# First stage of a one-launch decoder layer: where the squares of x are summed, where the own norm is applied, and how the first loads are cut

## Chip, cores, metric

One Trainium2 chip. The kernel runs on all 8 cores as one launch; each core computes 64 of the 512 output rows (16 from each quarter of the sequence) and exchanges nothing with the others. Every core computes the keys for all 512 rows itself. The metric is the device time of the slowest core in microseconds.

## The reference, cut to what matters

```python
h = rms_norm(x, norm_mix)                 # x (512, 2048)
z = h @ w_in                              # keys, queries, gates, mLSTM inputs, merge gates
att = diff_attention(...); hm = mlstm(...)
y = sigmoid(ga) * (att @ w_attn_br) + sigmoid(gm) * (hm @ w_mlstm_br)
x = x + y @ w_out
x = x + cross_attention(rms_norm(x), rms_norm(mem)) @ w_co
x = x + square(relu(rms_norm(x) @ w_up)) @ w_down
out = rms_norm(x)
# rms_norm(x, g) = x * rsqrt(mean(x * x, -1) + 1e-6) * g
```

All in float32. The change concerns the first `rms_norm` and the first product with `w_in`.

## The kernel before

All work is one list of steps, built by `Plan.build` (L252); every engine walks the same list and runs its part of each step, so the list is the order of each engine's queue. Weights come as 256 units of 1 MB through a ring of slots (`w_stream`, issued by SyncE in order, L598 to L644). Six slots are there from the start; others open when a stage has done with its memory (`LATER`, L57). SyncE issues a unit as soon as the slot's last reader is done, and waits in order for it.

The first stage, for x transposed (features on partitions, 16 tiles of 128 features by 512 tokens, in four chunks of 1 MB called `x_raw`):

- `x_in(c)`: ScalarE makes `xg_hi`, x times the gain, rounded to the matmul's short float (L1047); VectorE makes `xg_lo`, the remainder (L1268). Four tiles of 128x512 for each chunk; `xg_ready` counts chunks.
- `split(g)`: the key weights are cut in the same manner, two tiles of 128x256 at a time (group g): ScalarE `w_hi` (L1069), VectorE `ring_low` (L1341). ScalarE may be four groups ahead of TensorE.
- `key(b, u, group)`: TensorE multiplies a group: 12 matmuls of 512 columns, three for each pair of tiles (hi by hi, hi by lo, lo by hi; L803 to L805). Eight groups make a block of two 128-row keys; there are six blocks, and each group of block 0 waits for its chunk of x and its split.
- `x_sq(c)`: ScalarE squares a chunk into `x_sq` (L1060). GpSimd sums the squares over the chunk's four tiles and over the chunks, in 11 adds (L659 to L666), and TensorE sums over partitions (`x_sums`, L763, amid the gates). VectorE and ScalarE make `rs_bc`, 1/rms of every token (L1281, L1079, L1283), with which key results are scaled at `key_out` (L1352); `x_rs` transposes it (L770).
- `own_sq`, `own_norm`: the same for this core's own 64 tokens and the 12 that the convolution needs before them (`x_ext`, 76 columns): squares (ScalarE L1030), reduction and gain (VectorE L1238, L1242), sum over partitions (TensorE L722, between key groups 5 and 6), then `h_ext` is multiplied by 1/rms (L1249). VectorE also clears `q_maps` there (L1240).
- `gates(q)`: 32 matmuls for the mLSTM gates (L783).
- `own(n, i)`: projection n of the own tokens, unit i (L739, L742). Its last unit is evicted by ScalarE to `part` (L1090) and transposed back by TensorE (`fold`). Projections 0 to 6 read `h_ext`.

Behind this come projections and key blocks 1 to 5 in turn, the scores, the products of weights with x and the value weights (`x_nat` loads wait for the last key block, L615), then branches, output, cross attention and the MLP, whose weights are most of the stream. GpSimd's and SyncE's programs are written out apart from the list.

Of the kernel before, what the change touches and what calls it, by code (L numbers as in the profile page):

```python
# [32 lines left out]
P = 128  # L33
# [14 lines left out]
EPS = 1e-6  # L48
# [8 lines left out]
LATER = {"x_sq1": 1, "mweight1": 3, "keys": 3, "w_split": 1, "mix3": 1, "mix7": 1, "mix11": 1, "mix15": 1, "memory": 1,  # L57
         "branches": 2, "x1": 1, "cmix": 1}
PASSING = {"x_sq1": 1, "mweight1": 2, "w_split": 1}
# [49 lines left out]
class Plan:  # L109
# [121 lines left out]
    def keys(self, b, through, before={}):  # L231
# [3 lines left out]
        for u in range(2):  # L235
            unit = self.unit("w_in", 8 * u, 8, col, 256)
            for group in range(8 // GROUP):
                g = b * GROUPS + u * (8 // GROUP) + group
                self.split(min(g + AHEAD, (through + 1) * GROUPS - 1))
                for step in before.get(g % GROUPS, ()):  # L240
                    self.add(*step)
# [158 lines left out]
def hybrid_layer(nc, w_stream, w_gates, params, lam_rows, tables, x_own, x_all, x_rows, mem_all, out):  # L400
# [12 lines left out]
    def region(size):  # L413
# [9 lines left out]
    ident, fold_eye, ones = place("ident", [P, P]), place("fold_eye", [P, TOK]), place("ones", [P, P])  # L423
    select = place("select", [P, 4, P])
# [10 lines left out]
    var_ext, rs_ext = place("var_ext", [P, EXT]), place("rs_ext", [P, EXT])  # L435
# [32 lines left out]
    x_part = part  # L468
# [10 lines left out]
    x_sq = [place(f"x_sq{b}", [P, 4, SEQ], start) for b, start in enumerate((rs, r3 + 9 * KB))]  # L479
# [23 lines left out]
    ring_low += [place(f"ring_low{EARLY + s}", [P, UNIT], start, F32R) for s, start in enumerate(late[:LATER["x_sq1"] + LATER["mweight1"]])]  # L503
# [13 lines left out]
    x_loaded = [sem(f"x_loaded{c}") for c in range(4)]  # L517
    nat_loaded = [sem(f"nat_loaded{c}") for c in range(4)]
# [70 lines left out]
    with nc.Block() as block:  # L589

        @block.sync
        def _(sp):
# [4 lines left out]
            load(vec[:], params, vec_loaded)  # L597
            for u in range(len(PLAN.units)):  # L598

                for c in {0: (0,), 1: (1,), 2: (2, 3)}.get(u, ()):  # L600
                    if c == 2:
                        load(x_ext[:].rearrange("p k t -> p (k t)"), x_own, own_loaded)
                    load(x_raw[c][:].rearrange("p k t -> p (k t)"), x_all[c], x_loaded[c])
                if u == 2:
                    load(wif_raw[:].rearrange("p k g -> p (k g)"), w_gates, wif_loaded)
                    col = 0
                    for tile, width in ((dist, SEQ), (ident, P), (fold_eye, TOK), (ones, P)):
                        load(tile[:], tables[:, col:col + width], tables_loaded)
                        col += width
                    load(select[:].rearrange("p s t -> p (s t)"), tables[:, col:col + 4 * P], tables_loaded)  # L610
# [42 lines left out]
        def _(pool):  # L653
# [3 lines left out]
            for c in range(4):  # L657
                pool.wait_ge(x_sq_ready, c + 1)
                nc.gpsimd.tensor_tensor(x_sq[c % 2][:, 0:2, :], x_sq[c % 2][:, 0:2, :], x_sq[c % 2][:, 2:4, :], ALU.add).then_inc(pool_step, 1)  # L659
                pool.wait_ge(pool_step, max(2 * c, 1))  # L660
                ins = nc.gpsimd.tensor_tensor(x_part[c % 2][:], x_sq[c % 2][:, 0, :], x_sq[c % 2][:, 1, :], ALU.add)
                if c:

                    ins.then_inc(pool_step, 1)
                    pool.wait_ge(pool_step, 2 * c + 1)
                    ins = nc.gpsimd.tensor_tensor(x_part[c % 2][:], x_part[0][:], x_part[1][:], ALU.add)  # L666
                ins.then_inc(x_part_ready, 1)
# [12 lines left out]
        def _(pe):  # L680
# [970 lines left out]
```

## Time and profile before

| | us |
|---|---|
| median of two runs | 950.13 (932.74 and 967.53) |
| profiled execution | 934.54 |
| its span, first to last instruction, slowest core | 932.8 |
| the cores' spans | 924.5 to 932.8 |
| TensorE matmul busy in the span | 793.5 (85%) |
| VectorE, ScalarE, GpSimd busy | 190.3, 138.2, 38.1 |
| moved by DMA | 281.56 MB, 302 GB/s over the span |

The profile is of core 1, one execution. Times in it count from the span's start. "L803" is line 803 of the kernel; PE is TensorE's matmul, PEld its weight load, DVE VectorE, ACT ScalarE, POOL GpSimd, SP SyncE. Matmuls overlap, so each record is longer than the distance to the next.

### The profile page before, as it was taken

The page shows a single profiled execution, that of the slowest core. Times are in us where ns is not written, and L with a number is a line of the kernel's source. Part 1 is how long each engine was busy: PE and PEld are TensorE (multiplying, and loading weights), DVE is VectorE, ACT ScalarE, POOL GpSimd, SP SyncE. Part 2 cuts the span into 40 slices and gives each one's busy share as a digit, 9 for nine tenths or more (in the row PEclk, how much of TensorE's full clock was granted, in tenths as well). Part 3 has the DMA queues.
Part 4 walks back from the last instruction along what each step waited for, and adds up shares of the span by engine and source line. Part 5 has one row for each costly group of instructions (what it writes and reads, how often), then busy time and mean ns, then how long its engine had stood idle before and what let it go on. Part 6 is the DMA issues. An engine that isn't in the chain of part 4 may idle for free.

```text
span 932.8 us, 8330 instructions; the slowest of 8 cores (924.5 to 932.8 us)
## 1 busy us (share of the span) xinstructions
PE 793.5 (85%) x3574; PEld 397.9 (43%) x3574; DVE 190.3 (20%) x318; ACT 138.2 (15%) x228; POOL 38.1 (4%) x20
## 2 busy tenths in 40 slices
PE   4599999999999999999999999998666666666665
PEld 3467464565665788635553543332111211121111
DVE  3953542313222322240000111100000000000001
ACT  5514230313131322220000101000000000000000
POOL 2700000000000000050000000000000000000000
PEclk9799899989999999998888899888999999999998
DMA  9925685999495999999999999999999999999993
GB/s 287 319 91 165 190 278 171 332 312 331 161 316 168 330 344 345 319 344 347 340 337 341 337 344 339 339 340 344 339 339 337 344 342 339 341 342 341 339 338 124
DMA packets 39924, 281.56 MB, mean 302 GB/s; under 512 B 4560, under 2 KB 5200, under 8 KB 5840
## 3 DMA queue, kind: packets, MB, share of 16 engines
q1 hardware_dynamic: 39600, 278.94, 88.6%
q10 hardware_dynamic: 288, 2.10, 0.6%
q8 instruction: 28, 0.46, 0.2%
q14 instruction: 8, 0.07, 0.0%
HBM read 280.50 MB, written 0.52 MB: 301 GB/s over the span
## 4 chain that ended last, share of the span: by engine, by line
PE 56%; DMA 37%; DVE 4%; issue 1%; ACT 1%; SPq 0%; DVEq 0%
DMA ring<-w_stream 35%; PE acc L742 20%; PE key L803 5%; PE key L804 4%; PE key L805 4%; PE key L950 4%; PE key L966 3%; PE fold L900 3%; DMA x_raw<-x_all 2%; DVE xg_lo L1268 2%; PE acc L739 1%; PE aux L881 1%; PE aux L880 1%; PE aux L882 1%; PE fold L757 1%; PE aux L859 1%
## 5 line engine op out<-in xcount | busy, mean ns | idle before, releaser
L742 PE MATMUL acc<-ring,hid 128*64 128x512 f32 x512 | 126.1, 618 | 67.6 <-DMA ring<-w_stream 65.4
L742 PE MATMUL acc<-ring,normT 128*64 128x512 f32 (+1 forms) x576 | 136.8, 624 | 28.6 <-DMA ring<-w_stream 28.6
L803 PE MATMUL key<-xg_hi,w_hi 128*128 128x512 f32 x192 | 83.5, 435 | 26.3 <-DVE ring_low L1341 26.3
L742 PEld LDWEIGHTS acc<-ring,hid 128*64 128x64 f32 x512 | 32.6, 139 | 159.3 <-DMA ring<-w_stream 114.6
L742 PE MATMUL acc<-ring,h_ext 128*64 128x512 f32 x384 | 92.4, 620 | 0.0
L742 PEld LDWEIGHTS acc<-ring,normT 128*64 128x64 f32 x576 | 41.8, 147 | 117.5 <-issue 71.1
L1090 ACT ACTIVATE part<-acc 128x512 f32<-128x512 f32 (+2 forms) x26 | 15.2, 586 | 456.1 <-PE acc L742 448.3
L804 PE MATMUL key<-xg_lo,w_hi 128*128 128x512 f32 x192 | 81.1, 422 | 0.0
L805 PE MATMUL key<-xg_hi,ring_low 128*128 128x512 f32 x192 | 81.1, 422 | 0.0
L803 PEld LDWEIGHTS key<-xg_hi,w_hi 128*128 128x128 f32 x192 | 40.3, 210 | 40.3 <-DVE ring_low L1341 25.1
L742 PEld LDWEIGHTS acc<-ring,h_ext 128*64 128x64 f32 x384 | 25.7, 140 | 51.2 <-issue 50.3
L804 PEld LDWEIGHTS key<-xg_lo,w_hi 128*128 128x128 f32 x192 | 40.4, 211 | 8.6 <-issue 0.3
L805 PEld LDWEIGHTS key<-xg_hi,ring_low 128*128 128x128 f32 x192 | 40.1, 209 | 8.9
L1341 DVE TENSOR_TENSOR ring_low<-ring,w_hi 128x512 fp32r<-128x512 f32 x48 | 31.6, 687 | 45.1 <-ACT w_hi L1069 45.0
L1321 DVE TENSOR_TENSOR yT<-fold,x2T 128x512 f32<-128x512 f32 x2 | 1.4, 691 | 193.3 <-PE fold L757 193.3
L1069 ACT ACTIVATE w_hi<-ring 128x512 fp32r<-128x512 f32 x48 | 28.3, 624 | 54.9 <-PE key L805 48.4
L1333 DVE TENSOR_TENSOR relu<-relu,rs_own 128x512 f32<-128x512 f32 x8 | 5.5, 692 | 151.4 <-ACT relu L1106 151.4
L742 PE MATMUL acc<-ring,yT 128*64 128x512 f32 x128 | 32.5, 664 | 1.6 <-issue 1.6
L950 PE MATMUL key<-memg,ring 128*128 128x256 f32 x128 | 33.0, 423 | 0.0
L966 PE MATMUL key<-ring,memg 128*128 128x512 f32 x64 | 31.0, 640 | 0.0
L900 PE MATMUL fold<-ring,mixed 128*64 128x128 f32 (+1 forms) x384 | 30.9, 312 | 0.0
L950 PEld LDWEIGHTS key<-memg,ring 128*128 128x128 f32 x128 | 26.8, 212 | 7.7 <-issue 3.4
(215 smaller groups left out, 678.5 us busy)
## 6 DMA issues: line engine op xcount, KB each, us to landing
ring<-w_stream SPq DMA_DIRECT2D x256, 1024.0 KB, 28.7
x_raw<-x_all SPq DMA_DIRECT2D x4, 1024.0 KB, 15.7
x_nat<-x_rows SPq DMA_DIRECT2D x4, 1024.0 KB, 16.3
memg<-mem_all ACTq DMA_DIRECT2D x2, 1024.0 KB, 15.7
x_ext<-x_own SPq DMA_DIRECT2D x1, 608.0 KB, 16.9
out<-normT SPq DMA_DIRECT2D x2, 256.0 KB, 2.1
dist<-tables SPq DMA_DIRECT2D x1, 256.0 KB, 19.4
select<-tables SPq DMA_DIRECT2D x1, 256.0 KB, 17.3
```

What stands on the lines that cost most here:

```text
L739: ins = nc.tensor.matmul(bank[acc][0:EXT, :], src[:, k, :], w, start=k == 0, stop=k == nk - 1)
L742: ins = nc.tensor.matmul(bank[acc][e * TOK:(e + 1) * TOK, 0:half], src[:, k, :], w[:, e * half:(e + 1) * half], start=k == 0, stop=k == nk ...
L803: nc.tensor.matmul(bank[f"key{m}"][:], hi, xg_hi[:, k, :], start=k == 0, stop=False)
L804: nc.tensor.matmul(bank[f"key{m}"][:], hi, xg_lo[:, k, :], start=False, stop=False)
L805: ins = nc.tensor.matmul(bank[f"key{m}"][:], lo, xg_hi[:, k, :], start=False, stop=k == KD - 1)
L900: ins = nc.tensor.matmul(bank[name][e * TOK:(e + 1) * TOK, p * width:(p + 1) * width], mixed[k % 4][:, first + h, :], weights(unit)[:, at_ ...
L950: ins = nc.tensor.matmul(bank[f"key{m}"][:, 0:MEM], weights(unit)[:, j * 256 + m * P:j * 256 + (m + 1) * P], memg[:, k, :], start=k == 0, ...
L966: ins = nc.tensor.matmul(bank[f"key{m}"][:], memg[:, k, m * P:(m + 1) * P], weights(unit)[:, j * BLK:(j + 1) * BLK], start=k == 0, stop=k ...
L1069: nc.scalar.activation(w_hi[g % (AHEAD + 1)][:], raw[:, place_of], ACT.Copy).then_inc(split_hi, 1)
L1090: nc.scalar.activation(part[n % 2][0:rows, 0:cols], bank[acc][0:rows, 0:cols], ACT.Copy).then_inc(used[acc], 1)
L1268: ins = stt(out=xg_lo[:, 4 * c + k, :], in0=x_raw[c][:, k, :], scalar=column(V_MIX + 4 * c + k), in1=xg_hi[:, 4 * c + k, :].bitcast(F32), ...
L1341: tt(low[:, place_of], raw[:, place_of], w_hi[g % (AHEAD + 1)][:].bitcast(F32), ALU.subtract).then_inc(split_lo, 1)
```

## The change

- The steps of x and of the first weights come in halves: `x_in(c, half)` is two tiles. `xg_ready` counts tiles, and a key group waits for its own two. The order of the list is x_in of a chunk's halves, then that chunk's two splits, with squares of chunks 0 and 1 and a first add set between, and the rest of the squares and of the own norm behind all eight splits.
- SyncE's first loads: x chunk 0's first half, params, first half of unit 0, the other halves, chunks 1 and 2, then unit 1, chunk 3, `x_own`, gate weights, two loads of tables where there were five, lam, unit 2.
- ScalarE squares `x_raw` in place. VectorE adds chunks 0 and 1, 2 and 3, both sums, then halves that (three adds of 2048 columns, one of 1024); TensorE sums the last two tiles over partitions with two matmuls, behind the gates. GpSimd's 11 adds go; it clears `q_maps` in VectorE's place. Slot 6 opens with the first add (`x_sum0`), where it opened with `x_sq1`.
- `own_norm` stands behind `key_out` of block 0. Three matmuls with the token sums as the weight give one number for each row of a projection; its 1/rms (`rs_rows`) is the scale with which ScalarE evicts projections 0 to 6. `h_ext` keeps the gain alone.
- `x_rs` is the second of the steps that are laid between projection 0's units; it was the sixth.
- ScalarE does one tiny Copy before all else.

```diff
-        for c in range(2):
-            self.add("x_in", c)
-            self.split(2 * c + 1)
-        for c in range(2):
-            self.add("x_sq", c)
-        self.add("x_in", 2)
-        self.split(5)
+        for g in range(GROUPS):
+            c, half = divmod(g, 2)
+            self.add("x_in", c, half)
+            if g == 5:
+                self.add("x_sq", 1)
+            if half:
+                self.split(g)
+            if g == 1:
+                self.add("x_sq", 0)
+            if g == 5:
+                self.add("x_sum", 0)
+        self.add("x_sq", 2)
         self.add("own_sq")
-        self.add("x_in", 3)
-        for c in range(2, 4):
-            self.add("x_sq", c)
-        self.keys(0, 0, {GROUPS - 2: [("own_norm",)]})
+        self.add("x_sq", 3)
+        for part in range(1, 4):
+            self.add("x_sum", part)
+        self.keys(0, 0)
         for q in range(4):
             self.add("gates", q)
-            if q == 1:
-                self.add("x_sums")
+        self.add("x_sums")
         self.add("key_out", 0)
-        self.later += [("lam",), ("conv", 0), ("conv", 1), ("silu", 0), ("silu", 1), ("x_rs",), ("gate_sum",)]
+        self.add("own_norm")
+        self.later += [("lam",), ("x_rs",), None, ("conv", 0), ("conv", 1), ("silu", 0), ("silu", 1), ("gate_sum",)]
...
-            load(vec[:], params, vec_loaded)
...
+                if u == 0:
+                    load_x(0, 0, 2)
+                    load(vec[:], params, vec_loaded)
+                    load(ring[0][:, 0:UNIT // 2], w_stream[0, :, 0:UNIT // 2], w_early)
+                    load_x(0, 2, 4)
+                    load(ring[0][:, UNIT // 2:], w_stream[0, :, UNIT // 2:], w_loaded[0])
+                    load_x(1)
+                    load_x(2)
+                    continue
                 if u == 2:
+                    load_x(3)
+                    load(x_ext[:].rearrange("p k t -> p (k t)"), x_own, own_loaded)
                     load(wif_raw[:].rearrange("p k g -> p (k g)"), w_gates, wif_loaded)
...
+                    load(dist[:], tables[:, 0:SEQ], tables_loaded)
+                    load(masks[:], tables[:, SEQ:], tables_loaded)
...
-                elif freed == "x_sq1":
-                    sp.wait_ge(xg_ready, 2)
-                    sp.wait_ge(x_sq_ready, 2)
+                elif freed == "x_sum0":
+                    sp.wait_ge(x_summed, 1)
...
-            for c in range(4):
-                pool.wait_ge(x_sq_ready, c + 1)
...
+            pool.wait_ge(own_ss, 1)
+            nc.gpsimd.memset(q_maps[:], 0.0).then_inc(maps_cleared, 1)
...
-                    pe.wait_ge(tables_loaded, 16 * 5)
                     pe.wait_ge(own_ss, 1)
-                    nc.tensor.matmul(bank["aux0"][:, 0:EXT], ones[:], ss_ext[:], start=True, stop=True).then_inc(full["aux0"], 1)
+                    for e in range(2):
+                        nc.tensor.matmul(bank["aux0"][e * TOK:(e + 1) * TOK, 0:1], ss_ext[:, 0:TOK], ones[:, 0:1], start=True, stop=True)
+                    nc.tensor.matmul(bank["aux0"][0:EXT, 1:2], ss_ext[:], ones[:, 0:1], start=True, stop=True).then_inc(full["aux0"], 1)
...
-                    pe.wait_ge(x_part_ready, 4)
-                    nc.tensor.matmul(bank["fold1"][:], ones[:], x_part[3 % 2][:], start=True, stop=True).then_inc(full["fold1"], 1)
+                    pe.wait_ge(tables_loaded, 16 * 2)
+                    pe.wait_ge(x_summed, 4)
+                    for k in range(2):
+                        ins = nc.tensor.matmul(bank["fold1"][:], ones[:], x_raw[0][:, k, :], start=k == 0, stop=k == 1)
+                    ins.then_inc(full["fold1"], 1)
...
-                        pe.wait_ge(xg_ready, k // 4 + 1)
+                        pe.wait_ge(xg_ready, k + 1)
...
+            act.wait_ge(cleared, 1)
+            nc.scalar.activation(a_ss[0:TOK, 0:1], logf_rows[:, 0:1], ACT.Copy)
...
-                    if c >= 2:
-                        act.wait_ge(x_part_ready, c - 1)
-                    nc.scalar.activation(x_sq[c % 2][:], x_raw[c][:], ACT.Square).then_inc(x_sq_ready, 1)
+                    act.wait_ge(xg_ready, 4 * c + 4)
+                    nc.scalar.activation(x_raw[c][:], x_raw[c][:], ACT.Square).then_inc(x_sq_ready, 1)
...
+                    root = 1.0
+                    if n < FIRST["abr"]:
+                        act.wait_ge(own_rs, 1)
+                        root = rs_rows[0:rows, 1:2] if OWN[n][0] == "mq" else rs_rows[:, 0:1]
...
-                    tt(h_ext[:], h_ext[:], down_tiles(rs_ext[:], KD), ALU.mult).then_inc(h_ready, 1)
+                    nc.vector.reciprocal(rs_rows[:, 0:1], rs_rows[:, 0:1])
+                    nc.vector.reciprocal(rs_rows[0:EXT, 1:2], rs_rows[0:EXT, 1:2]).then_inc(own_rs, 1)
...
+                elif step == "x_sum":
+
+                    (part_of,) = numbers
+                    if part_of == 0:
+                        dve.wait_ge(x_sq_ready, 2)
+                        tt(x_raw[0][:], x_raw[0][:], x_raw[1][:], ALU.add).then_inc(x_summed, 1)
```

## Rows read from the trace of the kernel before

**Rows 1.** The page, its first line.

```profile
span 932.8 us, 8330 instructions; the slowest of 8 cores (924.5 to 932.8 us)
```

**Rows 2.** By stretch: length; PE, PEld, DVE, ACT, POOL busy; clock; DMA share; GB/s.

```profile
13.35:16.50 3.15, 3.15 (x8) 2.49 (x9) 1.80 (x3) 2.00 (x4) 0.00 (x0) 1.00 1.02 317
...
21.82:26.70 4.88, 4.88 (x19) 3.70 (x17) 2.59 (x2) 3.34 (x6) 4.72 (x4) 0.81 1.00 315
26.70:31.31 4.61, 0.00 (x1) 0.00 (x1) 4.61 (x5) 4.61 (x9) 2.66 (x2) 0.73 1.02 351
31.31:36.60 5.29, 5.29 (x13) 4.13 (x14) 5.01 (x4) 5.27 (x5) 3.82 (x2) 0.50 1.02 321
...
39.88:46.43 6.55, 0.00 (x1) 0.00 (x1) 6.55 (x7) 0.00 (x0) 5.52 (x3) 0.80 0.88 308
46.43:50.75 4.32, 4.32 (x11) 3.41 (x12) 2.75 (x4) 0.27 (x1) 0.00 (x0) 0.52 0.04 15
50.75:62.23 11.48, 11.48 (x49) 8.23 (x48) 2.82 (x2) 1.92 (x2) 0.00 (x0) 1.00 0.25 91
62.23:101.46 39.23, 39.23 (x146) 25.75 (x144) 19.31 (x36) 13.78 (x19) 0.00 (x0) 0.94 0.40 134
101.46:118.88 17.42, 15.67 (x66) 4.88 (x65) 11.04 (x28) 4.45 (x10) 0.00 (x0) 0.88 0.92 273
118.88:291.20 172.32, 171.73 (x718) 105.34 (x720) 49.41 (x101) 36.38 (x60) 0.00 (x0) 0.93 0.78 259
...
310.00:600.00 290.00, 282.38 (x1502) 162.12 (x1498) 53.78 (x86) 39.57 (x78) 14.22 (x3) 0.91 1.00 340
```

**Rows 3.** The chain of waits that ended last: start us, us, what.

```profile
36.67 7.77 DVE xg_lo L1268 x4
...
105.34 11.90 DMA ring<-w_stream
...
653.52 99.72 DMA ring<-w_stream x3
```

**Rows 4.** SyncE's waits, 40 to 292 us: total us, times, longest.

```profile
SPq L644 <- PE key L805: 152.3, 11, 26.4
SPq L644 <- PE acc L742: 69.6, 35, 2.8
```

**Rows 5.** ScalarE in order of time: start us, us, instruction, idle before and releaser.

```profile
7.82 1.28 ACT L1047 ACT_TABLE_LOAD   x1 [7.82 <-DMA x_raw<-x_all]
...
11.90 1.15 ACT L1069 ACTIVATE w_hi<-ring 128x512 fp32r<-128x512 f32 x2 [0.23 <-DMA ring<-w_stream]
14.50 2.56 ACT L1047 ACTIVATE xg_hi<-x_raw,vec 128x512 fp32r<-128x512 f32 x4 [1.44 <-DMA x_raw<-x_all]
...
18.01 3.70 ACT L1060 ACTIVATE x_sq<-x_raw 128x2048 f32<-128x2048 f32 x2
23.36 2.57 ACT L1047 ACTIVATE xg_hi<-x_raw,vec 128x512 fp32r<-128x512 f32 x4 [1.65 <-DMA x_raw<-x_all]
```

**Rows 6.** VectorE in order of time.

```profile
9.96 2.74 DVE L1268 SCALAR_TENSOR_TENSOR xg_lo<-x_raw,vec,xg_hi 128x512 fp32r<-128x512 f32 x4 [9.96 <-ACT xg_hi L1047]
...
31.78 2.38 DVE L1238 TENSOR_REDUCE ss_ext<-sq_ext 128x76 f32<-128x1216 f32 x1
...
35.27 1.36 DVE L1242 TENSOR_TENSOR h_ext<-x_ext,vec 128x1216 f32<-128x1216 f32 x1
...
60.10 3.35 DVE L1283 RECIPROCAL rs_bc<-rs_bc 128x512 f32<-128x512 f32 x1 [0.70 <-ACT rs_bc L1079]
```

**Rows 7.** GpSimd in order of time; one of its 11 adds of squares.

```profile
32.70 2.39 POOL L659 TENSOR_TENSOR x_sq<-x_sq 128x1024 f32<-128x1024 f32 x1 [3.26 <-ACT x_sq L1060]
```

**Rows 8.** TensorE in order of time.

```profile
57.65 1.02 PE L763 MATMUL fold<-part,ones 128*128 128x512 f32 x2
...
62.23 14.02 PE L739 MATMUL acc<-ring,h_ext 128*76 128x512 f32 x32
...
86.23 0.95 PE L770 MATMUL aux<-ident,rs_bc 128*128 128x1 f32 x8
```

More of the change, by code:

```diff
@@ L229, in own, with keys @@
                 self.unfolded = n
-    def keys(self, b, through, before={}):
+    def keys(self, b, through):
         col = C_MK + 256 * b if b < 2 else C_K + 256 * (b - 2)
@@ L239, in keys @@
                 self.split(min(g + AHEAD, (through + 1) * GROUPS - 1))
-                for step in before.get(g % GROUPS, ()):
-                    self.add(*step)
                 self.add("key", b, u, group, unit=unit)
@@ L502, in hybrid_layer @@
     ring += [place(f"ring{EARLY + s}", [P, UNIT], start) for s, start in enumerate(late)]
-    ring_low += [place(f"ring_low{EARLY + s}", [P, UNIT], start, F32R) for s, start in enumerate(late[:LATER["x_sq1"] + LATER["mweight1"]])]
+    ring_low += [place(f"ring_low{EARLY + s}", [P, UNIT], start, F32R) for s, start in enumerate(late[:LATER["x_sum0"] + LATER["mweight1"]])]
     assert cursor[0] <= nc.sbuf_usable_end, cursor[0]
@@ L595, in load, with load_x @@
                 sp.dma_start(dst, src).then_inc(done, 16)
-            load(vec[:], params, vec_loaded)
+            def load_x(c, first=0, end=4):
+                done = x_early if end == 2 else x_loaded[c]
+                load(x_raw[c][:, first:end, :].rearrange("p k t -> p (k t)"), x_all[c][:, first * SEQ:end * SEQ], done)
             for u in range(len(PLAN.units)):
[L600 to L603, printed above, removed]
+                if u == 0:
[7 more added lines that the diff above has]
+                    continue
                 if u == 2:
+                    load_x(3)
+                    load(x_ext[:].rearrange("p k t -> p (k t)"), x_own, own_loaded)
                     load(wif_raw[:].rearrange("p k g -> p (k g)"), w_gates, wif_loaded)
[L606 to L610, printed above, removed]
+                    load(dist[:], tables[:, 0:SEQ], tables_loaded)
+                    load(masks[:], tables[:, SEQ:], tables_loaded)
                     load(lam_in[:].rearrange("p a d -> p (a d)"), lam_rows, lam_loaded)
@@ L1065, in _ @@
                     slot, _, turn = PLAN.slots[key_units[g]]
-                    act.wait_ge(w_loaded[slot], 16 * turn)
+                    if g < GROUPS // 4:
+                        act.wait_ge(w_early, 16)
+                    else:
+                        act.wait_ge(w_loaded[slot], 16 * turn)
                     group_read(act, g)
@@ L1089, in _ @@
                     cols = BLK if OWN[n][0] == "mq" else OWN[n][5] // 2
-                    nc.scalar.activation(part[n % 2][0:rows, 0:cols], bank[acc][0:rows, 0:cols], ACT.Copy).then_inc(used[acc], 1)
+                    root = 1.0
+                    if n < FIRST["abr"]:
+                        act.wait_ge(own_rs, 1)
+                        root = rs_rows[0:rows, 1:2] if OWN[n][0] == "mq" else rs_rows[:, 0:1]
+                    nc.scalar.activation(part[n % 2][0:rows, 0:cols], bank[acc][0:rows, 0:cols], ACT.Copy, scale=root).then_inc(used[acc], 1)
                 elif step == "fold":
@@ L1262, in _ @@
                 elif step == "x_in":
-                    (c,) = numbers
-                    if c == 0:
+                    c, half = numbers
+                    if (c, half) == (0, 0):
                         dve.wait_ge(vec_loaded, 16)
-                    for k in range(4):
+                    for k in range(2 * half, 2 * half + 2):
                         dve.wait_ge(xg_hi_ready, 4 * c + k + 1)
-                        ins = stt(out=xg_lo[:, 4 * c + k, :], in0=x_raw[c][:, k, :], scalar=column(V_MIX + 4 * c + k),
-                                  in1=xg_hi[:, 4 * c + k, :].bitcast(F32), op0=ALU.mult, op1=ALU.subtract)
-                    ins.then_inc(xg_ready, 1)
-                    if c == 3:
+                        stt(out=xg_lo[:, 4 * c + k, :], in0=x_raw[c][:, k, :], scalar=column(V_MIX + 4 * c + k),
+                                  in1=xg_hi[:, 4 * c + k, :].bitcast(F32), op0=ALU.mult, op1=ALU.subtract).then_inc(xg_ready, 1)
+                    if (c, half) == (3, 1):
                         dve.wait_ge(wif_hi, 1)
```

67 lines of the change are left out of this document (34 added, 33 removed).

## The prediction

> **What bounds the kernel now.** I read the page first, then the busy time by stretch, the chain of waits, SyncE's waits, and last the instructions of the first 62 us engine by engine. The profiled execution took 934.5 us, 1.8 us more than its span [rows 1]; the sum below is made against it. The median of the two runs shown is 950.1 us, but they lie far apart (932.7 and 967.5), and the profiled execution agrees with the lower; I forecast for executions like these two.
>
> The kernel has two halves with different limits. From 310 us on the weight stream is back to back: DMA share 1.00 at 340 GB/s [rows 2], and the chain ends in single links of DMA nearly 100 us long [rows 3]. No engine work saved there would count. But when the stream becomes continuous is set by TensorE. Between 40 and 292 us SyncE waited 152 us for a key block and 70 us for a projection to give back weight slots [rows 4], and the DMA share is 0.40 from 62 to 101 us and 0.78 from 119 to 291 us, while TensorE is busy for 171.7 of 172.3 us [rows 2]. So the part before 291 us is TensorE's, and a microsecond that TensorE gains in the first stage moves the end by about as much, as long as the stream has slack to follow: idle DMA time from 46.4 to 101.5 us is 4.32 x 0.96 + 11.48 x 0.75 + 39.23 x 0.60 = 36 us.
>
> In that stage TensorE stands still three times: before the first matmul (13.35 us), for 4.61 us from 26.70, and for 6.55 us from 39.88 [rows 2]. What ends late before the two inner stalls is VectorE's xg_lo: ahead of the second, four of them take 7.77 us [rows 3], against 2.74 us for four when GpSimd is quiet [rows 6]. GpSimd is then adding squares [rows 7]. After each stall TensorE runs at the lower of its two clocks, 1.2 GHz: granted 0.50 for 5.29 us and 0.52 for 4.32 us [rows 2].
>
> **The change, step by step.** *First matmul.* Today x chunk 0 lands at 7.8 us, a table load of 1.28 us follows it, four xg_hi of 0.64 us each, and the weights land at 11.9 [rows 5]. In the new order the first half of x is issued first, then params, half the weights, the second half of x. Chunk 0 lands at 7.8 us and the 1 MB behind it 4.1 us later; so half a chunk is worth 2 us, and the first half should be there by about 5.6 us. The second ends where 1.5 MB are through, halfway between the two landings, 9.8 us, and 0.4 less since params no longer go first: 9.4. The early Copy moves the table load ahead of the data; even if it stayed behind, it would end before 9.4 and cost nothing. Then two xg_hi (1.3 us) and a split (0.58) follow on ScalarE; VectorE's last xg_lo ends at 11.5 and ring_low, as long as an xg_lo (0.69), gives the first matmul at 12.2. Gain 1.15 us; bounds 0 (halves land as late as wholes) and 2.0 (second half at 8.5).
>
> The Trainium skill ("DMA: Bandwidth & Descriptors", Rules for kernel authors) speaks against this: at least 1 MiB per transfer. From its measured table (64 KB 0.95 us, 1 MB 6.15 us) a half would take 3.4 us, 0.65 us lost for each pair, an estimate from that page; the gain below would then be some 1.3 us less. No transfer of 512 KB stands in the rows.
>
> *Groups 2 and 3.* Chunk 1 has the same bytes ahead of it as before (14.5 us [rows 5]). The square of chunk 0 (1.85 us) is done in ScalarE's wait for it. xg_hi 14.2 to 16.8, splits to 18.0, ring_low of group 2 ready at 18.2. TensorE, from 12.2, has done groups 0 and 1 at 19.2 (7 slow matmuls as now, in 3.15 us [rows 2], then 0.226 us each, see below). No stall.
>
> *Groups 4 and 5.* Chunk 2 now comes ahead of weights 1 and of x_own: at the stream's 3.1 us per MB about 17.3 us against 23.4 [rows 5]. ScalarE is by then the later one: xg_hi 18.0 to 20.5, square of chunk 1 to 22.4, splits to 23.5; weights 1 land at 20.4. ring_low at 23.6, TensorE is there at 24.7 to 25.3. This step takes away the 4.61 us.
>
> *Groups 6 and 7.* VectorE now makes the first add of 2048 columns here. Nearest row: 1216 columns in 1.36 us [rows 6], so 2.2 us; the strided reduction, 2.38 us for 1216, gives the upper bound, 4.0. At 2.2 it runs 24.3 to 26.5, four xg_lo to 29.3, the gate split to 29.7, ring_low 6 at 30.3. Chunk 3 lands at 23.5, so ScalarE is ahead. TensorE ends group 5 at 30.8 (all at 0.23) to 31.5. No stall, with 0.5 to 1.2 us to spare; at the upper bound ring_low 6 comes at 32.1, a stall of 0.6 to 1.3 us. This takes away the 6.55 us. It rests on xg_lo staying at 0.69 us, which the eleven GpSimd adds going away should bring. Of the new GpSimd work, clearing q_maps, the rows show no case beside VectorE: by the nearest row it could stretch an instruction from 0.69 to 1.9 us, but it runs after 33 us, when TensorE waits for none of VectorE's. By the Trainium skill ("SBUF — State Buffer", Who interferes with whom) a GpSimd instruction that only writes does not contend with a VectorE instruction that reads two inputs; by that it costs nothing.
>
> *Cold restarts and clock.* By the gates' end TensorE does 8 x 12 key matmuls and 32 for the gates, 128. Today 13 and 11 records stand in the slow stretches; those stretches end inside a matmul or two, so some 11 and 9 of the 24 and 56 matmuls behind the stalls are slow, at 0.226 us each 5.1 us less. (0.226: 47 matmuls in 11.48 less 0.86 us, granted 1.00 [rows 2].) In the new order only the first 7 are slow, 3.15 us as today. Longer work without a break may lower the grant: from 21.82 to 26.70 us it was 0.81 and matmuls came every 0.26 us. I let half of the 121 others go so (bounds none and all): 121 x 0.226 + 60 x 0.034 = 29.4 us. The gates end at 12.2 + 3.15 + 29.4 = 44.75 us; without stalls that is all there is ahead of them.
>
> *Given back.* The sums take two fp32 matmuls where there was one, at 0.86 us [rows 8], 1.7. own_norm becomes three tiny fp32 matmuls behind them; at 0.1 us a record [rows 8], 0.6.
>
> *What is queued behind the moved steps.* The squares of chunks 2 and 3, x_own's square, its reduction (2.38), h_ext (1.36) and three adds (2.2, 2.2, 1.1) run behind group 7's split: ScalarE to 33, VectorE to 40.4. TensorE asks for the sums after the gates, at about 44.75, and for h_ext after them; 4 us of cover, and each us beyond it costs one. x_own, behind weights 1 and chunk 3, lands at 26, used at 30. x_rs now stands behind the second unit of projection 0, 9.4 us after the gates; it needs the sums' chain: both sums matmuls 1.7, a reciprocal 3.35 [rows 6], the passes over 512 columns before and after it, four at 0.7 like an xg_lo, own variance 0.4; ready at 8.3. Cover 1 us. The scaling at eviction waits for own_rs, ready 9.6 us after the gates; the first eviction comes at 16. Two convolutions move behind the next splits, which have more cover then. SyncE's wait for slot 6 goes to the first add, 26.5; behind it stand only loads that the second key block reads, at 62 us and later. Fewer table loads and the dropped h_ext scaling save only work off the path: nothing.
>
> *Sum.* Projection 0 starts at 44.75 + 1.7 + 0.6 = 47.1 us; today it starts at 62.23 [rows 8]. Gain 15.1 us (start 1.15, stalls 11.16, slow matmuls 5.1, less 2.3 for clock, sums and own_norm), and 934.5 - 15.1 = **919.4 us**. With the start and the clock at their good ends 0.85 and 2.05 us more: 916.5. At the bad ends (no early start 1.15, the late add with a new cold start 1.3 + 2, all at 0.26 2.05, 1 for x_rs): 7.6 us left, 927.
>
> **Rivals.** *A wait takes the place of the stalls.* Chunk 3 or weights 1 land 3 us later than I think, since each is moved and small loads are slow, or VectorE's add holds back the last xg_lo: TensorE stands 4 us ahead of group 6 and restarts at 1.2 GHz (2 us). For it: the cover is 1 us and VectorE would be busy without a break from 23 to 40 us. Against: ScalarE paces chunks 1 to 3, not the landings. 919.4 + 6 = 925.4.
>
> *The stream hides it.* The end is DMA's; were the stream already the limit before 291 us, nothing would move: 934.5. For it: 0.92 of the DMA from 101 to 119 us, and TensorE lost 1.75 us there to a landing [rows 2]. Against: that load is not issued before TensorE frees its slot at 105 [rows 3], and the 36 idle us above are more than twice the gain.
>
> *Slower: the clock.* Without the stalls' rest the granted clock of the TensorE-bound stretch to 291 us could fall from 0.93 [rows 2]. The 229 us from 62 scale with it: the whole 15.1 us are lost at 0.93 / (1 + 15.1 / 229) = 0.872, and below that it ends slower; at 0.84, 919.4 + 24.5 = 944. For it: 310 to 600 us shows 0.91. Against: 50.75 to 62.23 us at 1.00 just behind a busy stretch.
>
> *More than the sum.* The stall at 117 us (1.75, and some 1.4 of slow matmuls as behind the others) closes too, as the weights get a longer run: 18.2, and with the full clock 20.3: 914.
>
> **Numbers.** Forecast 0.66 (916 to 927), a new wait 0.15, hidden 0.05, clock 0.04, more 0.10. The range 913 to 930 leaves out the hidden case, the clock and a little of each end. A measurement of this kernel tells about 2% (18.7 us) from no change; only the fourth rival passes that on the fast side (0.10), and half of the clock's on the other (0.02).
>
> **What would show it.** First matmul near 12.2 us; xg_lo never over 0.8 us; no idle of TensorE over 1 us between 12 and 100 us and one slow stretch only; gates ended by 45 us against 62.2; the second unit of projection 0 followed by x_rs without a stall; the last key block ended at about 276 against 291 us, and the stream full from there. A stall before group 6, a grant under 0.88 from 62 to 291 us, or an end of the keys that moves without the kernel's end would make me wrong.

## Result and profile after

The changed kernel takes 924.16 us (median of eleven runs, 922.0 to 925.7) against 934.2 for the kernel before (median of eight, 931.7 to 938.1); the ratio is 0.9889, 95% interval 0.9871 to 0.9906, so about 10.4 us less. That is no difference by 2%, and it lies in the forecast's range, but two thirds of the 15.1 us that the sum gave. Runs in which some cores were held to a lower clock are left out of every time here; of three experiments (`e2_params_first`, `e3_quiet_pool`, `e9_halves_contiguous`) that leaves one run each, and for the last two the table's means are over the four cores that kept their clock (2 to 5, and 0, 1, 4 and 5).

The profiled execution took 924.87 us. The first lines of its page:

```profile
span 923.0 us, 8338 instructions; the slowest of 8 cores (916.1 to 923.0 us)
## 1 busy us (share of the span) xinstructions
PE 797.3 (86%) x3580; PEld 398.3 (43%) x3580; DVE 185.9 (20%) x322; ACT 139.2 (15%) x230; POOL 17.3 (2%) x10
```

Its busy time by stretch, core 0, with the columns of [rows 2]:

```profile
15.02:21.08 6.06, 6.06 (x14) 4.77 (x15) 4.57 (x8) 5.68 (x9) 0.00 (x0) 1.00 1.00 329
21.08:24.60 3.52, 3.52 (x17) 2.82 (x16) 2.66 (x4) 3.52 (x5) 0.00 (x0) 1.00 0.99 320
24.60:45.32 20.72, 20.72 (x81) 16.89 (x79) 17.07 (x16) 11.10 (x15) 0.95 (x1) 0.81 1.00 315
45.32:49.98 4.66, 4.66 (x21) 3.34 (x20) 0.00 (x0) 0.00 (x0) 0.00 (x0) 0.99 1.00 367
...
52.16:91.40 39.24, 39.24 (x145) 25.78 (x145) 20.30 (x39) 16.06 (x23) 0.00 (x0) 0.93 0.38 135
91.40:110.00 18.60, 18.60 (x76) 7.05 (x75) 13.24 (x30) 5.71 (x11) 0.00 (x0) 0.87 0.88 282
110.00:279.30 169.30, 169.01 (x711) 103.09 (x711) 47.79 (x98) 35.57 (x57) 0.00 (x0) 0.94 0.79 261
310.00:600.00 290.00, 282.99 (x1462) 156.16 (x1464) 49.19 (x79) 35.44 (x69) 14.23 (x3) 0.90 1.00 339
```

PE is busy for the whole length of every stretch shown from 15.02 to 110 us: the two stalls of 4.61 and 6.55 us [rows 2] are gone, and so is the one of 1.75 us at 117 (of the other cores only core 0 had one there, 0.97 us). From 310 us the stream is full, 339 GB/s, as it was. What is left to read is the start and the pace. TensorE in order of time, core 0:

```profile
15.02 0.80 PE L806 MATMUL key<-xg_hi,w_hi 128*128 128x512 f32 x1 [15.02 <-DVE ring_low L1370]
...
20.30 0.63 PE L806 MATMUL key<-xg_hi,w_hi 128*128 128x512 f32 x1
20.73 0.51 PE L807 MATMUL key<-xg_lo,w_hi 128*128 128x512 f32 x1
21.08 0.40 PE L808 MATMUL key<-xg_hi,ring_low 128*128 128x512 f32 x1
21.31 0.40 PE L806 MATMUL key<-xg_hi,w_hi 128*128 128x512 f32 x1
...
49.98 1.88 PE L765 MATMUL fold<-x_raw,masks 128*128 128x512 f32 x4
...
52.16 7.07 PE L739 MATMUL acc<-ring,h_ext 128*76 128x512 f32 x16
59.07 0.95 PE L773 MATMUL aux<-masks,rs_bc 128*128 128x1 f32 x8
```

The first matmul starts at 15.02 us, not earlier than before but later. Fourteen matmuls follow 0.43 us apart, the pace at which 13 records fill 5.29 us at 0.50 granted [rows 2] (here the granted clock's column reads 1.00, as it does at the start of the kernel before), then some 15 come 0.23 apart, some 79 at 0.26 with 0.81 granted, and the last 20 at 0.23 again. The sums take 2.18 us from 49.98 with own_norm, projection 0 starts at 52.16 (62.23 in [rows 8]), and `x_rs` at 59.07 waits for nothing. ScalarE on the same core shows why the start is late:

```profile
0.75 1.28 ACT L1029 ACT_TABLE_LOAD   x1 [0.75 <-PEq L1673]
...
6.00 1.33 ACT L1056 ACTIVATE xg_hi<-x_raw,vec 128x512 fp32r<-128x512 f32 x2 [3.75 <-DMA vec<-params]
12.19 1.33 ACT L1056 ACTIVATE xg_hi<-x_raw,vec 128x512 fp32r<-128x512 f32 x2 [4.86 <-DMA x_raw<-x_all]
13.43 1.13 ACT L1080 ACTIVATE w_hi<-ring 128x512 fp32r<-128x512 f32 x2
```

The table load is out of the way, but ScalarE stands 4.86 us for x's second half, at 12.19 us; a whole chunk landed at 7.82 [rows 5]. And VectorE's `xg_lo`, all sixteen (shortest, median and longest in ns), with the first add behind it in order of time:

```profile
L1281 DVE SCALAR_TENSOR_TENSOR xg_lo<-x_raw,vec,xg_hi x16: 742/745/752, 6.8 to 30.6; 128x512 fp32r<-128x512 f32 x16
```

```profile
26.37 2.28 DVE L1296 TENSOR_TENSOR x_raw<-x_raw,x_raw 128x2048 f32<-128x2048 f32 x1
28.57 2.73 DVE L1281 SCALAR_TENSOR_TENSOR xg_lo<-x_raw,vec,xg_hi 128x512 fp32r<-128x512 f32 x4
...
31.50 1.28 DVE L1370 TENSOR_TENSOR ring_low<-ring,w_hi 128x512 fp32r<-128x512 f32 x2
```

None is stretched any more; the four that took 7.77 us [rows 3] take 2.73, and the add takes 2.28.

Means over the eight cores of the two profiled executions (us): first key matmul 13.9 before, 14.9 after; projection 0 starts at 63.1 and 51.3; the last key block ends at 289.2 and 277.5; the cores end at 929.3 and 919.0. So 11.8 us gained by projection 0 arrive whole at the end of the keys, and 10.3 at the end.

### The profile page after: what moved, and what is told of

Read it like the earlier page. It is cut to its first block, busy times and chain, and to the rows that moved or that the text cites. A ratio compares the mean times of both kernels' runs of the same rounds, so it can differ in the third digit from the quotient of the medians.

```text
span 923.0 us, 8338 instructions; the slowest of 8 cores (916.1 to 923.0 us)
## 1 busy us (share of the span) xinstructions
PE 797.3 (86%) x3580; PEld 398.3 (43%) x3580; DVE 185.9 (20%) x322; ACT 139.2 (15%) x230; POOL 17.3 (2%) x10
## 4 chain that ended last, share of the span: by engine, by line
PE 66%; DMA 31%; DVE 2%; issue 1%; ACT 1%; SPq 0%; DVEq 0%
DMA ring<-w_stream 29%; PE acc L742 26%; PE key L806 5%; PE key L807 5%; PE key L808 5%; PE key L953 4%; PE key L969 3%; PE fold L903 3%; PE acc L739 2%; PE fold L757 1%; PE aux L884 1%; PE aux L883 1%; PE aux L885 1%; DMA x_raw<-x_all 1%; PE aux L853 1%; PE aux L862 1%
## 5 line engine op out<-in xcount | busy, mean ns | idle before, releaser
L742 PE MATMUL acc<-ring,normT 128*64 128x512 f32 (+1 forms) x576 | 141.0, 641 | 24.0 <-DMA ring<-w_stream 24.0
L1105 ACT ACTIVATE part<-acc 128x512 f32<-128x512 f32 (+1 forms) x19 | 11.1, 586 | 443.9 <-PE acc L742 443.9
L742 PEld LDWEIGHTS acc<-ring,h_ext 128*64 128x64 f32 x384 | 25.8, 140 | 51.3 <-issue 50.5
L1370 DVE TENSOR_TENSOR ring_low<-ring,w_hi 128x512 fp32r<-128x512 f32 x48 | 31.7, 688 | 44.9 <-ACT w_hi L1080 44.8
L1080 ACT ACTIVATE w_hi<-ring 128x512 fp32r<-128x512 f32 x48 | 28.4, 623 | 53.7 <-PE key L808 50.1
## 6 DMA issues: line engine op xcount, KB each, us to landing
x_nat<-x_rows SPq DMA_DIRECT2D x4, 1024.0 KB, 15.4
```

The costliest lines, as they stand in the source:

```text
L742: ins = nc.tensor.matmul(bank[acc][e * TOK:(e + 1) * TOK, 0:half], src[:, k, :], w[:, e * half:(e + 1) * half], start=k == 0, stop=k == nk ...
L1080: nc.scalar.activation(w_hi[g % (AHEAD + 1)][:], raw[:, place_of], ACT.Copy).then_inc(split_hi, 1)
L1105: nc.scalar.activation(part[n % 2][0:rows, 0:cols], bank[acc][0:rows, 0:cols], ACT.Copy, scale=root).then_inc(used[acc], 1)
L1370: tt(low[:, place_of], raw[:, place_of], w_hi[g % (AHEAD + 1)][:].bitcast(F32), ALU.subtract).then_inc(split_lo, 1)
```

## Experiments

The sets of runs made together had different granted clocks (0.89 to 1.00), and the kernel before took 922 to 949 us; so ratios are compared within a set alone. Ratios are to the kernel before; the other columns are means over the cores of the profiled execution, in us. "Gates end" is the start of the last gate matmul. The kernel before has 13.9, 62.8, 63.1 and 289.2.

| set, run | ratio (95%) | first key matmul | gates end | projection 0 | keys end |
|---|---|---|---|---|---|
| 1 `e1_whole` | 0.9827 (0.9791 to 0.9862) | 13.3 | 44.8 | 47.3 | 263.7 |
| 1 `e2_params_first` | 907.73 us, before 921.7 to 925.9 | 15.4 | 47.1 | 49.6 | 266.1 |
| 1 `e3_quiet_pool` | 912.10 us, before 921.7 to 925.9 | 13.7 | 52.1 | 52.3 | 268.5 |
| 1 `e4_busy_pool` | 0.9942 (0.9909 to 0.9974) | 15.0 | 54.4 | 56.8 | 273.2 |
| 2 `e5_changed` | 0.9854 (0.9827 to 0.9881) | 15.4 | 47.0 | 49.4 | 266.5 |
| 2 `e6_whole_again` | 0.9831 (0.9800 to 0.9861) | 13.4 | 45.0 | 47.4 | 265.1 |
| 2 `e7_warm` | 0.9804 (0.9769 to 0.9838) | 13.6 | 43.6 | 46.0 | 262.9 |
| 2 `e8_quiet_order` | 0.9843 (0.9814 to 0.9873) | 14.1 | 47.4 | 47.6 | 264.4 |
| 3 `e9_halves_contiguous` | 904.68 us, before 922.1 and 922.2 | 12.7 | 44.3 | 46.7 | 262.8 |
| 4 `e10_changed` | 0.9891 (0.9867 to 0.9914) | 15.0 | 49.6 | 52.5 | 287.7 |
| 4 `e11_contiguous` | 0.9865 (0.9842 to 0.9888) | 12.8 | 47.3 | 50.1 | 285.3 |
| 4 `e12_contiguous_warm` | 0.9863 (0.9836 to 0.9889) | 12.9 | 46.3 | 49.2 | 284.1 |

Two questions were put: what made the first matmul late (halves as such, the place of params, or the halves' layout), and what had made the two stalls (GpSimd's adds, or the order of the list).

### The late start

**`e1_whole`.** The changed kernel with x chunk 0 and the first weights in whole loads, params first.

```diff
-                    load_x(0, 0, 2)
                     load(vec[:], params, vec_loaded)
-                    load(ring[0][:, 0:UNIT // 2], w_stream[0, :, 0:UNIT // 2], w_early)
-                    load_x(0, 2, 4)
-                    load(ring[0][:, UNIT // 2:], w_stream[0, :, UNIT // 2:], w_loaded[0])
+                    load(x_raw[0][:].rearrange("p k t -> p (k t)"), x_all[0], x_loaded[0])
+                    load(ring[0][:], w_stream[0], w_loaded[0])
...
```

> The changed kernel with x chunk 0 and the first weights loaded whole and params ahead of them, as before the change; all else as changed. Theory D (cutting the first loads in halves delays them: the second half of x landed at 11.4 to 12.6 us on the eight cores where the whole chunk landed at 7.8 to 8.9): the first matmul comes at 12.6 to 13.6 us instead of 14.2 to 15.4, and the kernel takes 1 to 2 us less than the changed one, about 922.5 us. Rival (the halves help, and something else on ScalarE or VectorE set the first matmul): first matmul no earlier than 14.2 us and a time of 924 us or more.

Whole loads bring the first matmul to 13.3 us on average (12.3 to 14.2), against 14.9 to 15.4 in the three profiles of the changed kernel. It is the cutting that costs; the rest of the change keeps its gain without it.

**`e2_params_first`.** The halves stay, params go ahead of them.

```diff
-                    load_x(0, 0, 2)
                     load(vec[:], params, vec_loaded)
+                    load_x(0, 0, 2)
                     load(ring[0][:, 0:UNIT // 2], w_stream[0, :, 0:UNIT // 2], w_early)
```

> The changed kernel with params issued ahead of the first half of x; the halves stay. Theory P (the late second half comes from the many short rows of params in the middle of the stream): the second half lands at about 9.5 to 10.5 us, first matmul 12.2 to 13.2 us. Theory D (it comes from the cut itself): second half still at 11 to 12.6 us, first matmul within 0.5 us of the changed kernel's 14.2 to 15.4.

Params land at 2.6 to 3.2 us now, x's second half still at 12.1 to 13.9, and the first matmul comes at 15.0 to 16.8. The place of params is not the cause.

The windows say what is. From 5 to 9 us on core 3, with the columns of [rows 2] (share of DMA time, then GB/s, last): the kernel before,

```profile
5.00:9.00 4.00, 0.00 (x0) 0.00 (x0) 0.00 (x0) 1.15 (x1) 0.00 (x0) 1.00 0.99 326
```

the changed kernel,

```profile
5.00:9.00 4.00, 0.00 (x0) 0.00 (x0) 0.64 (x1) 1.33 (x2) 0.00 (x0) 1.00 0.91 193
```

and `e1_whole`:

```profile
5.00:9.00 4.00, 0.00 (x0) 0.00 (x0) 0.28 (x1) 1.12 (x2) 0.00 (x0) 1.00 0.96 326
```

The engines are busy for 0.91 of the time in the changed kernel but move 193 GB/s instead of 326. The queue does not stand; each byte takes longer. A half of x is 128 rows of 4 KB that lie 8 KB apart in HBM (their pitch, from the start of one row to the start of the next), and so is a half of the weights. Either the size of the transfers is at fault, or that pitch.

**`e9_halves_contiguous`.** The changed kernel, with the two arrays laid out so that each half is one contiguous block of 512 KB; size and order of the loads stay.

```diff
+            def halves_of(src, half):
+                return src[half * P // 2:(half + 1) * P // 2, :].rearrange("r (h c) -> (r h) c", h=2)
...
-                    load(ring[0][:, 0:UNIT // 2], w_stream[0, :, 0:UNIT // 2], w_early)
+                    load(ring[0][:, 0:UNIT // 2], halves_of(w_stream[0], 0), w_early)
...
+    def half_by_half(a):
+        return np.ascontiguousarray(a.reshape(P, 2, -1).transpose(1, 0, 2)).reshape(P, -1)
+
+    stream[0] = half_by_half(stream[0])
```

> The changed kernel with the two halves of x chunk 0 and of the first weights each lying in one piece in HBM (the host lays them out half by half; every row is still 4 KB, every transfer still 512 KB). In the changed kernel the cores moved 140 to 190 GB/s from 5 to 9 us, while these halves were in flight, where whole loads moved 300 to 326. Theory R (the halves are slow because their 4 KB rows lie 8 KB apart): 300 GB/s or so from 5 to 9 us, second half landed by 10 us, first matmul at 12 to 13 us. Rival (4 KB rows, or two transfers where there was one, are the cost): 140 to 200 GB/s, second half at 11 to 13 us, first matmul at 14 to 16 us as in the changed kernel.

The same stretch of core 3, first in `e9_halves_contiguous`, then in `e11_contiguous`, the same kernel run again:

```profile
5.00:9.00 4.00, 0.00 (x0) 0.00 (x0) 1.41 (x2) 1.33 (x2) 0.00 (x0) 1.00 0.90 277
5.00:9.00 4.00, 0.00 (x0) 0.00 (x0) 1.41 (x2) 1.13 (x2) 0.00 (x0) 1.00 0.91 247
```

At the same DMA share 277 and 247 GB/s are moved. Over the eight cores it is 247 to 291 in these two executions, 126 to 197 in the changed kernel, and 274 to 326 with whole loads (the kernel before and `e1_whole`). In `e9_halves_contiguous` x's second half lands at 9.4 to 10.2 us and the first matmul comes at 12.3 to 13.0. All four halves are there at 10.7 to 11.6 us; the changed kernel has them at 13.1 to 15.1, and `e1_whole` has the same 2 MB at 10.8 to 12.8. The page counts the same packets in both kernels:

```profile
DMA packets 39780, 281.56 MB, mean 304 GB/s; under 512 B 4416, under 2 KB 4800, under 8 KB 5952
```

(the changed kernel's line differs in the mean, 305). With size and number of the packets and the order of the loads equal, the pitch is what is left (x's chunk 0 is laid out like the weights, by the same helper).

**`e10_changed` and `e11_contiguous`.** The changed kernel and the kernel of `e9_halves_contiguous`, side by side with more runs, to see what the start is worth at the end.

> The changed kernel once more, beside the next two on one chip: first matmul at 14.2 to 16.5 us, a ratio to the kernel before of 0.985 to 0.989.

> The changed kernel with both halves of x chunk 0 and of the first weights contiguous in HBM, timed. Theory R (the 8 KB pitch of the halves made them slow, and the 2.5 us at the first matmul reach the end): first matmul at 12.2 to 13.1 us, the last key block ended 2 to 3 us earlier than in e10_changed, 2 to 3 us less in all. Rival (the weight stream or the clock takes it back): keys ended earlier, the time within 0.7 us of e10_changed.

The first matmul comes 2.2 us earlier (12.8 against 15.0), the gates end 2.3 earlier, the keys 2.4, and the cores 3.3 on average (926.5 against 929.8). The medians lie 1.8 us apart, 932.3 and 934.1, but the intervals of the ratios overlap: shown as far as the keys, likely at the end.

**`e6_whole_again`** beside **`e5_changed`** put the same question to whole loads.

> The changed kernel itself, to be read beside the next two on one chip. Theory D (the halves cost): first matmul at 14.2 to 15.5 us, a time 1 to 2 us above the same kernel with whole first loads. Rival (no cost of the halves that reaches the end): the two within 0.7 us.

> The changed kernel with whole first loads and params first, the same kernel as e1_whole, beside e5_changed: first matmul at 12.3 to 14.2 us; by theory D 1 to 2 us below e5_changed, by the rival within 0.7 us of it.

Again 2.0 us at the first matmul and at projection 0, 1.4 at the end of the keys (one core of `e6_whole_again` had a stall of 3.09 us at 164 us; without it 2.3), and 3.1 in the cores' mean end, 908.7 against 911.8. The ratios differ by 0.0023 and their intervals overlap, so at the end alone this is inconclusive.

### The stalls

**`e3_quiet_pool`.** The kernel before, with one change: GpSimd's adds are left out, so the squares are never summed; a memset of 0.53 us stands in their place.

```diff
-                nc.gpsimd.tensor_tensor(x_sq[c % 2][:, 0:2, :], x_sq[c % 2][:, 0:2, :], x_sq[c % 2][:, 2:4, :], ALU.add).then_inc(pool_step, 1)
...
-                ins.then_inc(x_part_ready, 1)
+                nc.gpsimd.memset(x_part[c % 2][:], 16.0).then_inc(x_part_ready, 1)
```

> The kernel before with GpSimd's 11 adds of squares left out: it writes a constant into the sums, so the norm of x is not computed and the output is not the reference's; every wait and every other instruction is as before. Theory G (GpSimd's adds, which read, slow VectorE's xg_lo, and that made the two stalls): xg_lo stays under 0.8 us, the first stall falls from 4.6 to under 1 us, the second begins earlier and is about 3.6 us, the first group after it starts near 37 instead of 46.4 us, and the kernel takes some 9.5 us less, about 925 us. Rival L (the stalls came from the order of the list and from waiting for whole chunks): both stalls stay, 933 to 937 us.

`e3_quiet_pool`, core 3: VectorE's `xg_lo`,

```profile
L1260 DVE SCALAR_TENSOR_TENSOR xg_lo<-x_raw,vec,xg_hi x16: 743/747/753, 10.0 to 34.4; 128x512 fp32r<-128x512 f32 x16
```

VectorE and ScalarE in order of time ahead of group 6, and where TensorE restarts:

```profile
27.56 2.39 DVE L1230 TENSOR_REDUCE ss_ext<-sq_ext 128x76 f32<-128x1216 f32 x1
30.23 0.91 DVE L1232 MEMSET q_maps<- 128x1024 f32 x1 [0.28 <-ACT xg_hi L1039]
31.06 1.36 DVE L1234 TENSOR_TENSOR h_ext<-x_ext,vec 128x1216 f32<-128x1216 f32 x1
32.45 2.74 DVE L1260 SCALAR_TENSOR_TENSOR xg_lo<-x_raw,vec,xg_hi 128x512 fp32r<-128x512 f32 x4
```

```profile
30.17 3.70 ACT L1052 ACTIVATE x_sq<-x_raw 128x2048 f32<-128x2048 f32 x2
33.78 1.14 ACT L1061 ACTIVATE w_hi<-ring 128x512 fp32r<-128x512 f32 x2
```

```profile
36.12 0.80 PE L795 MATMUL key<-xg_hi,w_hi 128*128 128x512 f32 x1 [3.17 <-DVE ring_low L1333]
```

The sixteen `xg_lo` are as short as in the changed kernel, although memsets of GpSimd run beside the last four. The first stall is gone on all cores but one (0.97 us there). Of the second 3.15 to 3.19 us are left on every core, where the kernel before had 6.45 to 7.6. The gates end at 52.1 on average, against 62.8. In what is left, VectorE is busy for 4.66 us with x_own's reduction, the clearing of `q_maps` and `h_ext` before it reaches `xg_lo`, and ScalarE squares two chunks before it splits group 6. This points to the order of the list, not to GpSimd.

**`e8_quiet_order`.** `e3_quiet_pool` with the order changed as well: own_sq behind the last split, own_norm behind the first quarter of the gates. The squares are not summed here either.

```diff
+        self.add("x_in", 3)
+        self.split(GROUPS - 1)
         self.add("own_sq")
-        self.add("x_in", 3)
...
-        self.keys(0, 0, {GROUPS - 2: [("own_norm",)]})
+        self.keys(0, 0)
         for q in range(4):
             self.add("gates", q)
+            if q == 0:
+                self.add("own_norm")
...
```

> e3_quiet_pool (the kernel before, GpSimd's adds left out, so the norm of x is not computed) with the list's order changed as well: chunk 3 and all eight splits come ahead of the squares of x_own and of chunks 2 and 3, and own_norm stands behind the first quarter of the gates. Theory O (the 3.2 us that e3_quiet_pool still stood before group 6 are the own reduction, q_maps and h_ext on VectorE and two squares on ScalarE ahead of the last splits): no stall over 1 us before group 6, gates ended near 47 us instead of 51 to 52, and some 5 us less than e3_quiet_pool, a ratio to the kernel before of about 0.983. Rival (the landing of chunk 3 sets it): the stall stays over 2 us, ratio about 0.989.

No stall ahead of group 6 is left (two cores stand 1.3 us ahead of group 4), and the gates end at 47.4, 4.7 earlier than in `e3_quiet_pool`. So the 6.55 us had two causes: the adds going away took about half, and the order took the rest. At the gates' end, over both stalls, the adds are worth 10.7 us (62.8 to 52.1) and the order 4.7.

**`e4_busy_pool`.** The other direction: the changed kernel, with eleven adds of GpSimd put back on a tile of zeros that nothing reads, released by the squares.

```diff
+            for c in range(4):
+                pool.wait_ge(x_sq_ready, c + 1)
+                for _ in range(3 if c else 2):
...
+                    nc.gpsimd.tensor_tensor(busy[:, 0:width, :], busy[:, 0:width, :], busy[:, 0:width, :], ALU.add).then_inc(busy_done, 1)
```

> The changed kernel with 11 adds of the old sizes put back on GpSimd, on a tile of zeros of its own, released by the same squares; nothing waits for them in the first stage. Theory G: xg_lo of the last chunk goes from 0.69 to 1.6 to 2.5 us each, the split for group 6 comes 5 to 7 us later, and with 3.7 us of cover TensorE stands 1 to 3 us and starts again at 1.2 GHz: 2 to 6 us more, 926 to 930 us. Rival L: no stall, 923 to 925 us.

`e4_busy_pool`, core 0, VectorE in order of time, the adds of GpSimd, and TensorE ahead of group 6:

```profile
27.15 3.42 DVE L1381 TENSOR_TENSOR ring_low<-ring,w_hi 128x512 fp32r<-128x512 f32 x2 [0.76 <-ACT w_hi L1091]
30.49 3.12 DVE L1307 TENSOR_TENSOR x_raw<-x_raw,x_raw 128x2048 f32<-128x2048 f32 x1
33.53 5.98 DVE L1292 SCALAR_TENSOR_TENSOR xg_lo<-x_raw,vec,xg_hi 128x512 fp32r<-128x512 f32 x4
```

```profile
33.52 4.79 POOL L674 TENSOR_TENSOR busy<-busy 128x1024 f32<-128x1024 f32 x3 [2.06 <-ACT x_raw L1079]
```

```profile
40.44 0.79 PE L817 MATMUL key<-xg_hi,w_hi 128*128 128x512 f32 x1 [5.33 <-DVE ring_low L1381]
```

The stall ahead of group 6 is back on every core, 4.3 to 5.4 us, more than expected, and the ratio is 0.9942; so with the adds left running this order does not close it. VectorE has its own add of 3.12 us in this queue, too; without that some 2.2 us of the stall would be left, an estimate (5.33 less 3.12) that no run tests. Nothing that VectorE reads depends on the adds; they stretch its instructions by running beside them, four `xg_lo` from 2.73 to 5.98 us. Together with `e3_quiet_pool` this bears out a rule of the Trainium skill ("SBUF — State Buffer", Who interferes with whom): a VectorE instruction with two SBUF inputs contends with a GpSimd instruction that reads SBUF, not with one that only writes it.

### The slow matmuls

**`e7_warm`.** `e1_whole` with eleven matmuls on zeros ahead of the first key group, released when x lands.

```diff
+            pe.wait_ge(x_loaded[0], 16)
...
+            for i in range(WARM):
+                ins = nc.tensor.matmul(bank["fold0"][:], zeros[:, 0:P], zeros[:, 0:BLK], start=True, stop=True)
...
```

> e6_whole_again with 11 matmuls of zeros on TensorE between the landing of x chunk 0 and the first key matmul, into a bank that is opened anew later. Theory C (7 to 14 matmuls behind the first idle stretch run at 1.2 GHz, 0.43 us each where 0.23 would do, and that reaches the end): the key matmuls are slow for at most 3, the gates end some 1.5 to 2.5 us earlier, and the kernel takes 1.5 to 2 us less than e6_whole_again. Rival (the granted clock falls as much sooner, or the stream takes it back): within 0.7 us of it.

`e7_warm`, core 0, TensorE in order of time:

```profile
9.56 4.71 PE L718 MATMUL fold<-wif 128*128 128x512 f32 x11 [9.56 <-DMA x_raw<-x_all]
14.11 0.39 PE L813 MATMUL key<-xg_hi,w_hi 128*128 128x512 f32 x1
14.33 0.40 PE L814 MATMUL key<-xg_lo,w_hi 128*128 128x512 f32 x1
```

The key matmuls start at the fast pace; at most three are slow on a core, where `e6_whole_again` has 7 to 14. The gates end 1.4 us earlier than there, and the keys 2.1 (1.2 without the core that stalled). Against `e6_whole_again` that isn't shown to reach the end: the ratios differ by 0.0027 with intervals that overlap, and the cores end at 908.8 us on average here and at 908.7 there. The times, 912.15 to 914.8 us, lie below all six of `e5_changed` (915.45 to 921.43), which differs by the halves as well. The ratio, 0.9804, is the lowest of all: of the kernels run this one comes out best, some 18 us ahead of the kernel before (0.0196 of 932 us), though its interval overlaps that of the changed kernel by 0.0011.

**`e12_contiguous_warm`.** The same before the kernel with contiguous halves, with 18 matmuls.

> e11_contiguous with 18 matmuls of zeros on TensorE from the landing of the first half of x. Theory C (slow matmuls behind the first idle stretch are lost time): at most 3 slow key matmuls, gates ended 1.5 to 2.5 us earlier than in e11_contiguous, and as much in all; with R the fastest of the three, about 4 to 5 us below e10_changed. Rival: within 0.7 us of e11_contiguous.

Here the zeros ended ahead of the first key matmul on all cores but one. On core 4, with 2.4 us between, seven key matmuls were slow again, on core 6, with 3.3 us, nine; on the five with 0.5 to 2.2 us only the first was. The gates end 1.0 us earlier than in `e11_contiguous`, the keys 1.2, the time is the same (medians 931.8 and 932.3). In the time a warm start isn't shown to pay, beside contiguous halves or whole loads.

## Why the prediction held, and where it failed

Projection 0 started at 52.16 us on the profiled core instead of 47.1. The 5.1 us between them are 2.8 for the first matmul, 1.3 for slow matmuls and 1.1 for the pace behind them, less 0.1 for the sums. The times of the two profiled executions are 9.7 us apart, 5.4 short of the 15.1. That the time still lies inside the forecast's "916 to 927" is in part luck. The late first matmul (1.7 us later than before on the profiled cores) lies outside the bound of its term, and the 1.3 us of slow matmuls had no bound; what covered them was the 4.3 us set aside for a late add and for `x_rs`, which did not come.

- **What bounds the kernel: right.** TensorE is busy without a break from 15 to 110 us and for 169.0 of the 169.3 us behind that, while the DMA share is 0.38 (52 to 91 us) and 0.79 (from 110), and what it gains by projection 0 (11.8 us) it has at the end of the keys (11.7). The stream could follow. That 10.3 of it stand at the end lies within the spread of the cores: from the end of the keys to the end of a core it takes 639.6 to 644.4 us after and 636.7 to 642.9 before. Whether the 1.4 us is a loss stays open.
- **First matmul: failed.** The step that failed is the landing of x's second half, "halfway between the two landings, 9.8 us, and 0.4 less": it took the halves to share the rate of the wholes. They landed at 11.4 to 12.6 us, and instead of 1.15 us gained, 1.0 was lost on average. The sum's own lower bound, "halves land as late as wholes", was not low enough. The forecast of 12.2 was met nearly when the halves were contiguous: second half at 9.2 to 10.8, first matmul at 12.0 to 13.6 in `e9_halves_contiguous` and `e11_contiguous`. The Trainium skill's rule of 1 MiB per transfer ("DMA: Bandwidth & Descriptors", Rules for kernel authors) warned with the right sign. But the same 512 KB, contiguous, do not show the loss (the 2 MB are there as early as with whole loads); in these runs the pitch of the rows made it.
- **Groups 2 to 5: right**, though chunk 2 landed at 20.2 us on the profiled core (19.1 to 21.8 on all) and not at 17.3; the late first matmul covered that.
- **Groups 6 and 7: right in the result, incomplete in the cause.** `xg_lo` stayed at 0.74 to 0.75 us, the add took 2.28 of 2.2 forecast, no stall came. But the text lays the 6.55 us to `xg_lo` alone, and taking GpSimd's adds away leaves 3.17 of it; the other half hung on the steps that the change moves behind the last split (`e3_quiet_pool`, `e8_quiet_order`).
- **Cold restarts and clock: mechanism right, two terms too small.** Only one slow stretch is left, but "only the first 7 are slow" became 14 on the profiled core (6.06 us) and 7 to 14 over the cores. At 0.26 us came some 79 matmuls and not 60, and the fast ones at 0.234 and not 0.226.
- **Given back: right.** 2.18 us for the sums and own_norm against 2.3. For `x_rs` 1/rms was there 6.7 us behind the gates, and the bank that it writes was free of own_norm's sums at 8.2 (8.3 forecast for both); TensorE reached it at 9.1 and did not wait, so the cover of 1 us held.
- **Rivals.** No wait took the place of the stalls, and the granted clock from 110 to 279 us is 0.94, not below the 0.93 of before. The stall at 117 us closed in this profile, as the last rival said, and it brought no more than the sum; at the fuller clock of the second set, stalls of 0.9 to 2.8 us stood on most cores at about 100 us.

## What to carry to other kernels

Where VectorE's instructions with two inputs set a stage's pace, an elementwise pass on GpSimd beside them is not free: look for the same instruction at two lengths, and move the pass, or put it where nothing waits. A stall may have two causes in one queue; take one away alone and see what is left before the whole of it is booked as gain. A load that is cut to come earlier should be cut into pieces that are contiguous in HBM, or the second may come later than its share of the bytes says: here at 11.4 to 12.6 us where 9.4 was forecast, and at 9.2 to 10.8 once the pieces were contiguous.

## What was not expected of the hardware

- 128 rows of 4 KB at a pitch of 8 KB moved 193 GB/s at a DMA share of 0.91 (core 3, 5 to 9 us), the same packets side by side 277 and 247, whole rows of 8 KB 326.
- The number of key matmuls at the slow pace after the first wait varies from 7 to 14 between cores of one execution (`e6_whole_again`).
- The granted clock differs between sets of runs of the same kernel more than the change is worth: from 110 to 260 us it was 1.00 in `e5_changed` and 0.91 in `e10_changed` (core 0), and the kernel before took 929 to 935 us in the one set and 942 to 949 in the other.
